# A layer kernel on eight cores: x high and x low side by side in one matmul for 32 of the product units, the sample row on VectorE, and five units moved ahead of the last key tile

## The diff under test

For the 32 units of q, zp, zn and the first half of ga (two chunks of each), the high and low parts of each of the 64 own rows lie side by side as 128 stationary columns. Each k-step is two matmuls, with w high and with w low, in place of three. The pairs of result rows are summed in the transposition, by a matmul with a constant of pairs. The sample row of these chunks is computed by VectorE, one multiply-add of 128x512 for each k-step, and brought in by matmuls with a column of ones. `BETWEEN` holds 41 units in place of 36, and the attention steps of the four tiles follow each other by three slots in place of four, on fewer slots.

```diff
-NCONST = 155 + 4 * OWN
+K_PAIR = 155 + 4 * OWN
+K_ONE = K_PAIR + NR
+NCONST = K_ONE + 1
...
-BETWEEN = (0, 5, 4, 4, 4, 4, 4, 3, 3, 3, 2, 0)
+BETWEEN = (0, 5, 5, 5, 4, 4, 4, 4, 4, 3, 3, 0)
...
+TWIN = {(kind, c) for kind in ("q", "zp", "zn", "ga") for c in range(2)}
...
+TWINS = [(u[0], u[1] // PARTS[u[0]]) for u in TURNED if (u[0], u[1] // PARTS[u[0]]) in TWIN]
+TWIN_NO = {c: n for n, c in enumerate(TWINS)}
+def chunk_of(u):
+    return (u[0], u[1] // PARTS.get(u[0], 1))
...
-        xo = sb("xo", [P, KD, 2, NX], F32R)
+        xo_pairs = sb("xo_pairs", [P, KD, NX, 2], F32R)
...
-        nat = sb("nat", [NX, 2, CHUNK])
+        nat = sb("nat", [P, 2, CHUNK])
+        xs = sb("xs", [P, KD])
+        zs = ga[:, :, :].rearrange("p (b c) r -> p b (c r)", b=2)[:, :, 0:CHUNK]
+        xo = xo_pairs[:, :, :, :].rearrange("p k r s -> p k s r")
...
+            def twin_product(u, bank):
+
+                high, low = high_of(u), low_of(u)
+                part, kt = u[1] % PARTS[u[0]], 4 * PARTS[u[0]]
+                pe.wait_ge(lo_done, SPLIT_NO[u] + 1)
+                for kk in range(4):
+                    k, cs = part * 4 + kk, slice(kk * CHUNK, (kk + 1) * CHUNK)
+                    rows = xo_pairs[:, k, HALO:HALO + OWN, :].rearrange("p r s -> p (r s)")
+                    pe.matmul(bank[:, :], rows, high[:, cs], start=(k == 0), stop=False)
+                    last = pe.matmul(bank[:, :], rows, low[:, cs], start=False, stop=(k == kt - 1))
+                last.then_inc(unit_used, 1)
+
...
                     pe.wait_ge(const_in, 96)
+                if chunk_of(u) in TWIN_NO:
+                    c = TWIN_NO[chunk_of(u)]
+                    pe.wait_ge(z_done, c + 1)
+                    for i in range(4):
+                        out = pb[BANK[m]][:, i * NR:(i + 1) * NR]
+                        pe.matmul(out, nat[:, m % 2, i * P:(i + 1) * P], cst[:, K_PAIR:K_PAIR + NR], start=True, stop=False)
+                        last = pe.matmul(out[:, S_COL:NR], zs[:, c % 2, i * P:(i + 1) * P], cst[:, K_ONE:K_ONE + 1],
+                                         start=False, stop=True)
+                    last.then_inc(turned, 1)
+                    return
                 for i in range(tiles):
...
                         pe.wait_ge(ol_done, 1)
-                    product(u, *rows_of.get(kind, (xo, kept)), pb[BANK[m]])
+                    if chunk_of(u) in TWIN_NO:
+                        twin_product(u, pb[BANK[m]])
+                    else:
+                        product(u, *rows_of.get(kind, (xo, kept)), pb[BANK[m]])
...
-                n, width = (NX if u[0] == "u" else NR), (GATES if u[0] == "gn" else CHUNK)
+                n, width = (NX if u[0] == "u" else P if chunk_of(u) in TWIN_NO else NR), (GATES if u[0] == "gn" else CHUNK)
...
-                (late(8), turn_blocks), (late(11), sample_blocks), (late(15), group_sums),
-                (late(17), lambda: sample_scores(0)), (late(18), sample_window), (late(21), lambda: sample_scores(1)),
-                (late(27), turn_sample), (late(29), lambda: sample_values(0)), (late(31), lambda: sample_values(1)),
-                (late(33), turn_sample_out))
-            for n, stage in ((7, turn_probs), (3, scores), (10, values)):
+                (late(5), turn_blocks), (late(8), sample_blocks), (late(12), group_sums),
+                (late(14), lambda: sample_scores(0)), (late(15), sample_window), (late(17), lambda: sample_scores(1)),
+                (late(22), turn_sample), (late(24), lambda: sample_values(0)), (late(26), lambda: sample_values(1)),
+                (late(28), turn_sample_out))
+            for n, stage in ((6, turn_probs), (3, scores), (8, values)):
-                    side.setdefault(late(n + 4 * t), []).append(lambda t=t, stage=stage: stage(t))
+                    side.setdefault(late(n + 3 * t), []).append(lambda t=t, stage=stage: stage(t))
...
+            def sample_product(u, r):
+                part, c = u[1] % PARTS[u[0]], TWIN_NO[chunk_of(u)]
+                z = zs[:, c % 2, :]
+                slot_in(dve, u)
+                if part == 0 and c >= 2:
+                    dve.wait_ge(turned, CHUNK_NO[TWINS[c - 2]] + 1)
+                for kk in range(4):
+                    w, k = r[:, kk * CHUNK:(kk + 1) * CHUNK], 4 * part + kk
+                    if k == 0:
+                        last = dve.tensor_scalar(z, w, xs[:, 0:1], None, ALU.mult)
+                    else:
+                        last = stt(z, w, xs[:, k:k + 1], z, ALU.mult, ALU.add)
+                    if k == 4 * PARTS[u[0]] - 1:
+                        last.then_inc(z_done, 1)
+                    dve.drain()
...
             def split_lo(u):
                 r, h, lo = parts(u)
+                if chunk_of(u) in TWIN_NO:
+                    sample_product(u, r)
                 dve.wait_ge(hi_done, SPLIT_NO[u] + 1)
+                if u[0] == "xo":
+                    dve.tensor_copy(xs[:, :].unsqueeze(2), r[:, :, NX - 1:NX])
+                    dve.drain()
...
-                (late(34), gated_hi))
-            behind = stages(*((late(4 + 4 * t), lambda t=t: exps(t)) for t in range(4)))
+                (late(29), gated_hi))
+            behind = stages(*((late(4 + 3 * t), lambda t=t: exps(t)) for t in range(4)))
...
+    k[:, K_PAIR + 1:K_PAIR + 1 + OWN] = np.repeat(np.eye(OWN), 2, axis=0)
+    k[:, K_ONE] = 1.0
```

More of the change, by code:

```diff
@@ L262, in build @@
         nat_done, turned, posted = sem("nat_done"), sem("turned"), sem("posted")
+        z_done = sem("z_done")
         const_in, page_in, idx_ready = sem("const_in"), sem("page_in"), sem("idx_ready")
@@ L887, in _ @@
                 (after(("w1", 3), 1), lambda: sigmoid_hidden(1)), (after(("zn", 7), TURN + 1), sigmoid_z),
-                (late(0), pooled_hi, queries), (late(2), keep_values), (late(5), block_exp), (late(13), sample_block_exp),
-                (after(("ga", 15), TURN + 1), sigmoid_ga), (late(21), sample_window_exp), (late(23), sample_exp),
+                (late(0), pooled_hi, queries), (late(2), keep_values), (late(3), block_exp), (late(10), sample_block_exp),
+                (after(("ga", 15), TURN + 1), sigmoid_ga), (late(17), sample_window_exp), (late(19), sample_exp),
                 (after(("gb", 15), TURN + 1), sigmoid_gb),
-                (late(34), gated_hi))
-            behind = stages(*((late(4 + 4 * t), lambda t=t: exps(t)) for t in range(4)))
+                (late(29), gated_hi))
+            behind = stages(*((late(4 + 3 * t), lambda t=t: exps(t)) for t in range(4)))
             for t in range(4):
-                for n, stage in ((7, keep_probs), (11, keep_out)):
-                    side.setdefault(late(n + 4 * t), []).append(lambda t=t, stage=stage: stage(t))
+                for n, stage in ((6, keep_probs), (9, keep_out)):
+                    side.setdefault(late(n + 3 * t), []).append(lambda t=t, stage=stage: stage(t))
                 side.setdefault(after(("b", 2 * t + 1), TURN + 1), []).append(lambda t=t: merged_hi(t))
@@ L1248, in _ @@
                 (("kv", 10), sample_queries), (late(0), identity, pooled_lo), (late(1), keep_values), (late(2), block_max),
[L1249 to L1253, removed]
+                (late(4), block_weights), (late(6), keep_blocks),
+                (late(9), sample_block_max), (late(11), sample_block_probs), (late(13), rank_blocks),
+                (late(15), choose_blocks), (late(16), lambda: sample_max(0)), (late(17), sample_window_max), (late(18), lambda: sample_max(1)),
+                (late(20), sample_probs), (late(22), keep_turned),
+                (late(27), keep_sample_out), (late(28), gate_out), (late(30), gated_lo))
             for n, stage in ((3, maxima), (5, weigh)):
                 for t in range(4):
-                    side.setdefault(late(n + 4 * t), []).append(lambda t=t, stage=stage: stage(t))
+                    side.setdefault(late(n + 3 * t), []).append(lambda t=t, stage=stage: stage(t))
             for t in range(4):
```

## The computation

```python
h = x @ w_in + b_in     # columns: u | z_pool | q | k/v of 3 branches | branch gates | z_nsa | g_mrg (a, b)
y_pool = pool_mix(u, ...)
o_nsa  = nsa_attend(q, ...)            # compressed, selected and window branches
a = (y_pool * silu(z_pool)) @ w_up_pool
b = (o_nsa * silu(z_nsa)) @ w_up_nsa
h = (sigmoid(g_a) * a + sigmoid(g_b) * b) @ w_out
y = layer_norm(ALPHA * x + h, ln_g, ln_b)
```

## Where the time went without the edit

| | |
|---|---|
| time, median of 3 | 556.28 us |
| profiled execution, span of the slowest core (all cores) | 558.5 us (540.3 to 558.5) |
| PE / DVE / ACT / POOL busy | 498.4 / 333.4 / 263.8 / 121.0 us |
| share of the chain of waits: PE / DMA / DVE / ACT | 71% / 13% / 4% / 3% |
| DMA moved | 138.27 MB, mean 248 GB/s |
| 100 to 200 us: PE, DVE busy; DMA share, rate | 90.69, 45.35 us; 0.75, 226 GB/s |
| 200 to 265 us: the same | 64.41, 33.77 us; 0.80, 216 GB/s |
| 400 to 450 us: the same | 50.00, 37.55 us; 0.95, 314 GB/s |
| last copy of a key tile (L938) begins | 284.3 us |

### Profiler output for the unedited kernel

The page is one execution under the profiler, slowest core; times in us unless marked ns, Lnnn a source line. Parts: engine busy times, 40 slices in busy tenths (PEclk is TensorE's granted clock), DMA queues, the critical chain, the costliest instruction groups (busy, mean ns, idle before and its releaser), DMA issues.

```text
span 558.5 us, 7930 instructions; the slowest of 8 cores (540.3 to 558.5 us)
## 1 busy us (share of the span) xinstructions
PE 498.4 (89%) x3036; PEld 367.0 (66%) x3036; DVE 333.4 (60%) x345; ACT 263.8 (47%) x221; POOL 121.0 (22%) x110
## 2 busy tenths in 40 slices
PE   0899978999399999999999969999999999799970
PEld 0896857887296887978789635664565456465570
DVE  1665525260536464465716767778779567687883
ACT  3546233250425443333433666586367656576621
POOL 2028900037200001010000880006482010000002
PEclk9999997999699999999999989999999999899995
DMA  8999987694858696986855999995799979999901
GB/s 237 311 296 288 286 188 239 193 309 144 229 190 259 208 291 119 237 277 176 279 140 185 277 311 337 339 316 194 231 286 303 348 227 255 341 331 343 342 5 38
DMA packets 22508, 138.27 MB, mean 248 GB/s; under 512 B 3822, under 2 KB 3966, under 8 KB 7394
## 3 DMA queue, kind: packets, MB, share of 16 engines
q1 hardware_dynamic: 17592, 124.09, 70.6%
q0 software_dynamic: 4880, 13.69, 10.0%
HBM read 136.56 MB, written 2.31 MB: 249 GB/s over the span
## 4 chain that ended last, share of the span: by engine, by line
PE 71%; DMA 13%; DVE 4%; another core or an unknown queue 3%; issue 3%; ACT 3%; DVEq 1%; SPq 0%; ACTq 0%
DMA raw<-units 13%; PE bank L502 11%; PE bank L503 11%; PE bank L504 11%; PE bank L487 8%; PE bank L488 8%; PE bank L489 8%; DVE raw_r L926 3%; ACT hi L772 2%; PE bank L542 2%; PE bank L645 1%; PE bank L671 1%; PE bank L706 1%; PE bank L618 1%
## 5 line engine op out<-in xcount | busy, mean ns | idle before, releaser
L926 DVE TENSOR_TENSOR raw_r<-raw,hi 128x2048 fp32r<-128x2048 f32 (+1 forms) x110 | 247.1, 2254 | 118.9 <-ACT hi L772 117.6
L772 ACT ACTIVATE hi<-raw 128x2048 fp32r<-128x2048 f32 (+1 forms) x110 | 206.3, 1884 | 150.5 <-DMA raw<-units 116.8
L487 PE MATMUL bank<-xall,hi 128*128 128x256 f32 (+1 forms) x384 | 110.8, 289 | 19.6 <-DVE raw_r L926 19.6
L502 PE MATMUL bank<-hi,xo 128*66 128x512 f32 (+2 forms) x272 | 106.4, 393 | 8.7 <-DVE raw_r L926 8.7
L489 PE MATMUL bank<-xall,raw_r 128*128 128x256 f32 (+1 forms) x384 | 110.1, 287 | 0.0
L488 PE MATMUL bank<-xall,hi 128*128 128x256 f32 (+1 forms) x384 | 110.0, 287 | 0.0
L504 PE MATMUL bank<-raw_r,xo 128*66 128x512 f32 (+2 forms) x272 | 104.6, 387 | 0.6 <-issue 0.6
L503 PE MATMUL bank<-hi,xo 128*66 128x512 f32 (+2 forms) x272 | 104.9, 387 | 0.0
L487 PEld LDWEIGHTS bank<-xall,hi 128*128 128x128 f32 x384 | 74.6, 194 | 20.4 <-issue 19.8
L488 PEld LDWEIGHTS bank<-xall,hi 128*128 128x128 f32 x384 | 74.8, 195 | 0.3
L489 PEld LDWEIGHTS bank<-xall,raw_r 128*128 128x128 f32 x384 | 74.3, 193 | 0.0
(11 more groups left out here) (254 smaller groups left out, 581.4 us busy)
## 6 DMA issues: line engine op xcount, KB each, us to landing
raw<-units SPq DMA_DIRECT2D x112, 1024.0 KB, 16.9
raw<-x_all SPq DMA_DIRECT2D x4, 1028.0 KB
raw<-units SPq DMA_DIRECT2D x2, 512.0 KB, 14.2
raw<-x_own SPq DMA_DIRECT2D x1, 640.0 KB
gain_b<-ln POOLq DMA_DIRECT2D x1, 528.0 KB, 8.9
shift_b<-ln POOLq DMA_DIRECT2D x1, 528.0 KB, 14.3
xnat<-x_nat POOLq DMA_DIRECT2D x1, 528.0 KB, 20.5
y<-xnat SPq DMA_DIRECT2D x4, 130.0 KB
```

Source lines behind the costliest of these rows:

```text
L487: pe.matmul(out, wh, xall[:, 0, k, cols], start=(k == 0), stop=False)
L502: pe.matmul(out, x[:, k, 0, rows], high[:, cs], start=(k == 0), stop=False)
L772: act.activation(h, r, ACT.Copy).then_inc(hi_done, 1)
L926: dve.tensor_tensor(lo, r, h.bitcast(F32), ALU.subtract).then_inc(lo_done, 1)
```

## Forecast, written ahead of the run

The prediction took TensorE to bound the key phase before the change and VectorE after it, with transfers setting the pace behind it. Its sum was 556.3 + 13 - 16 = 553 us, range 541 to 566.

## Timing with the edit

Run time went up by 10.1%.

The changed kernel took 614.75 us (median of 4 runs, 610.17 to 619.51) against 556.0 us of the kernel before in the same session: ratio 1.101, 95% interval 1.092 to 1.111. The forecast was 553 us, 62 us too low.

A forecast was written before the change was run, and what follows sets the result against it.

The forecast's parts named there:

- Who bounds the key phase: Key phase, up to the last key tile: TensorE bounds it before; afterwards VectorE does, and saved matmuls turn into waits.
- The size of the row work: VectorE's 128 multiply-adds on 128x512 in the key phase: 0.65 us each, 2.6 us more per unit, 83 us in all.
- The group of a key tile and four new units: One group in the key phase: 23.6 us with VectorE as the bound, against 22.8 us before.
- The term that failed: Whole key phase, five units longer and with part of the old transfer stalls absorbed: 13 us added.
- Behind the last key tile: Later phase, paced by transfers at 314 GB/s: five units fewer, 3.3 us each, 16 us less.
- The matmuls saved: Product units, ahead of the last key tile: 128 fewer matmuls of 0.23 us, worth 29 us of TensorE.
- The strongest slower case in the prediction: Key phase: multiply-adds cost 1 us, a group takes 26.4 us, the phase grows by 26 us; end at 566 us.

## Looking back

### Why the prediction was wrong

**The main cause.** The change made the kernel 10.1% slower by two things that multiply. One is the new form of 32 units (high and low rows side by side, the sample row on VectorE), the other the new order (41 units in place of 36 ahead of the last key tile, attention steps closer together). VectorE's multiply-adds for the sample row cost 5.7%, about 32 us: with the new form in the old order the kernel took 586.6 us, a ratio of 1.053 to the kernel before, and 556.4 us, a ratio of 0.996, once the multiply-adds alone were left out; in the new order the two ratios were 1.101 and 1.0415, again 5.7% apart. The new order costs 3.5% by itself (577.5 us, interval of the ratio 1.027 to 1.043) and 4.5% to 4.6% together with the form. What was to be the gain, 128 fewer matmuls, came out as 0.4% where the multiply-adds were left out, which is not told from nothing (interval 0.991 to 1.002).

**Who bounds the key phase: right in kind.** The prediction said that VectorE becomes the bound, because splits run only two units ahead of TensorE, and that the saved matmuls turn into waits. The trace shows it: in the old order TensorE's waits for the low part at the new units came to 28.4 us on core 6, and to 5.4 us without the multiply-adds. In the changed kernel they were 43.2 us on core 4, 16.2 us of them one wait behind the late store of u.

**The size of the row work: too small.** The prediction took a multiply-add of 66x512 of the kernel before, 0.99 us, and estimated 0.65 us for one of 128x512 "by width", 2.6 us a unit. But that row is as wide, 512 elements a partition. A straight line between VectorE's 128x258 step (0.48 us) and its 128x2048 step (2.29 us) of the kernel before gives an estimate of 0.74 us. The 128x512 multiply-add took 0.75 us (742 to 761 ns over 120), the next one started 0.80 us after it, and the four of a unit with the drain took 3.37 us, or 3.10 us where the first is the shorter scaling. That is 106 us over 32 units in place of 83. The Trainium skill, "VectorE: DVE Perf Modes", section "The TRN2 errata — SBUF-src ops pay a fixed extra latency per instruction", gives (N + 151)/0.96 ns for a float32 tensor_tensor, which makes four short ones dearer than one long one. The trace agrees for the 128x2048 subtraction, 2.29 us; the multiply-add of 512 columns is 60 ns above the 0.69 us of that formula.

**The group of a key tile and four new units: 23.6 us forecast, 27.0 and 27.2 us measured on core 4.** The prediction took 12.6 us from one key tile's copy to the start of the next key tile and 11 us for that tile. It was 13.6 us to the low part, and the tile ended 13.0 us later. The kernel before took 22.8 and 23.3 us for such a group, so VectorE as the bound cost about 4 us a group where the prediction had 0.8. Part of this second size is TensorE's clock: behind two gaps, in which it waited for splits, the granted clock was 0.60 over 3 us, where the kernel before had 1.00 throughout. Over core 4's whole key phase it was 0.91 against 0.99 before. What the clock alone costs was not tested.

**The term that failed: 13 us for the whole key phase.** The prediction booked 13 us for the key phase in all, five more units, VectorE as the bound and "a part of the old transfer stalls absorbed" together. It was 63 us on core 4. By the ratios above about one half of it is the row work as the bound, and the other the five units moved ahead. The order alone, all products in the old form, already took 26.7 us there, of which five units of twelve matmuls of 0.23 us are 13.8 us, and the same 13.7 us come back behind the last key tile. So the move is worth nothing where TensorE bounds both phases, and anything else that the new order brings is loss. One such thing was in the diff to be seen: the scaling of `uT` waits for the store of u, and now stands right behind the eighth key tile, whose own stores GpSimd issues first. That tile's group grew from 24.8 to 45.5 us on core 4, 11.7 us of it VectorE's wait for that store. With the store issued earlier it was 33.6 us; the kernel's time, 611.1 us against 614.8, doesn't tell what that is worth, but with the multiply-adds left out the same edit took it from 585.5 to 574.6 us. The prediction never looked at what a step that moves with the units waits for. Old stalls were absorbed in small part only: the transfers of units held 10.1% of core 4's chain in the key phase before (29 us of 285) and 6.6% after (23 us of 349).

**Behind the last key tile: the size right, the reason not shown.** 16 us less were forecast, and 13.9 us were measured on core 4, 13.8 in the mean of the eight cores; with the order alone it was 13.7 and 13.5. The reason given was that transfers set the pace there, at 314 GB/s from 400 to 450 us. In just that stretch TensorE was busy for all 50 us, and the chain on that core, the slowest, held no transfer. Behind the last key tile as a whole the units' transfers held 22% of core 4's chain (305 to 540 us). And 13.8 us is also what the five units' matmuls take, so how near the figure came is in part luck.

**The matmuls saved: the saving, not its worth.** The prediction's 29 us of TensorE for 128 matmuls is right as a size: they started 0.23 us apart in both forms. Not counted were the turn, which grew from four transpositions to eight matmuls for each 512 channels, 1.7 us in place of 0.4 and so 10 us for eight chunks, and waits for splits. With the multiply-adds left out in the old order, core 4's key phase, which holds 27 of the 32 units, was 3.3 us shorter, with 9.1 us less of busy TensorE. Where the rest of the saving went was not traced. The strongest slower case in the prediction, 566 us, had the right mechanism, but it too lacked the order's own cost.

**What stays open.** Of the order's 19 us, one core's trace places 13: about 6 in the wait for the store of u, the rest in two other groups with one more unit each, about 3.4 us ahead of the fourth key tile and 3.8 us ahead of the tenth, beyond the unit's own 2.76 us. Core 1's key phase grew by 9 us more than core 4's, about 3 us of it by the sixth tile and the rest at the ninth, tenth and twelfth. Whether that is transfers, gathers or other cores' traffic was not tried. The new order also costs more with the new form (4.5%) than alone: the twelfth tile's group took 24.6 to 30.1 us on the eight cores with the multiply-adds left out, and 18.8 us in the old order with one unit fewer, and on core 4 its longest piece in the chain is a wait of 7.7 us for a unit's transfer. The early store of u was not tried with the order alone.

### What to carry to other kernels

Work moved from the engine that bounds a phase to one that seems to have slack must be summed over the look-ahead window, not over the phase: here VectorE was idle for 139 of the 285 us of core 4's key phase, more than the 106 us of row work, but splits ran only two units ahead, and about 32 us of that work came onto the kernel's time. When an order is changed, list for each step that moves along what it waits for and who issues that, and price both phases by the same unit: a unit moved between two phases bound by the same engine gains nothing. Before saving matmuls, count the short ones that the new layout adds.

### What the runs showed of the hardware

A matmul of 512 moving columns took the same 393 ns in the records with 128 stationary columns as with 66, and the next one started 0.23 us after it with either. A float32 matmul of one single column still took 236 ns in the records, against 279 ns for 66 columns, and 0.20 us in place of 0.25 from start to start, so that the sums and injections of this kernel are paid by their number. A float32 multiply-add of 128x512 on VectorE took 0.75 us where the scaling of the same shape (L974) took 0.48 us. And two waits of TensorE, of 2.3 and 1.8 us with 3.8 us of matmuls between them, were followed by a granted clock of 0.60 over 3 us; in the kernel before, without such waits, the same group ran at 1.00.
